# Reordering ScalarE's work in a mixer loop and moving one normalisation, in a one-core decoder layer

## What was changed

In the mixer group, on ScalarE: the third Tanh and the Exp of the recurrence move up behind the first two Tanhs; the Ln of the group norm moves from the slack after the first SiLU of `z` to between those two, and the one-element SiLU that reloaded the table is dropped; the Sqrt moves ahead of `from_T(4)`; `evac(g, 10)`, the evacuation of the next group's first projection, moves ahead of `from_T(8)`. On VectorE `tokens(2)` goes ahead of `weights(0)`. Before the expert loop, the scaling of `e` by its root mean square moves from GpSimd to VectorE, takes the gain `g_ple` with it, and the ScalarE, VectorE and TensorE waits there change: the row products `wrow` go to banks 7 and 6, behind `ers`, and the loop is entered behind `rows` and `wrow`. In `gate_out` an operation with three inputs becomes one with two.

```diff
--- before.py
+++ after.py
@@ -414,10 +414,10 @@
         pe_mid = Steps(sem("pe_mid"), ["st", "pT", "route"] + [f"ht{i}" for i in range(4)] + ["cum", "ht4", "ht5"]
                        + [f"e{j}" for j in range(8)] + ["erms", "rows", "wrow"])
         act_mid = Steps(sem("act_mid"), ["sqf0", "sqf1", "st"] + [f"sqf{j}" for j in range(2, 6)] + ["pT", "sqf6", "sqf7", "rsq"]
-                        + [f"hi{i}" for i in range(4)] + ["exp", "hi4", "hi5"] + [f"e{j}" for j in range(8)] + ["erl", "wrow", "ers"])
+                        + [f"hi{i}" for i in range(4)] + ["exp", "hi4", "hi5"] + [f"e{j}" for j in range(8)] + ["ers", "wrow"])
         dve_mid = Steps(sem("dve_mid"), [n for j in range(8) for n in (f"x2_{j}", f"xf{j}", f"acc{j - 1}") if n != "acc-1"]
                         + ["acc7", "rsF", "M", "dsub", "pick0", "wAB", "steps", "rows"])
-        e_sum, e_norm = sem("e_sum"), sem("e_norm")
+        e_sum = sem("e_sum")
         tok_f32, tok_lo = sem("tok_f32"), sem("tok_lo")
         accf = back[0][:]
         acce = Gs[:, 0:T]
@@ -703,9 +703,6 @@
                     pool.wait_ge(e_sum, j)
                 ins = eng.tensor_copy(acce, sq[:, 0, :]) if j == 0 else eng.tensor_tensor(acce, acce, sq[:, j, :], ALU.add)
                 ins.then_inc(e_sum, 1)
-            pool.wait_ge(act_mid.sem, act_mid.at("ers"))
-            for k in range(KC):
-                eng.tensor_tensor(eT[:, k, :], eT[:, k, :], rs2, ALU.mult).then_inc(e_norm, 1)
 
 
         @block.scalar
@@ -825,13 +822,14 @@
                     if j == 0:
                         act.wait_ge(lru_tail.sem, lru_tail.at(g, 0))
                     ch.tell(act_f(zs[:, j, :], bP[(5 + j) % 2][:, 0:T], ACT.Silu), proj_free, 6 + j)
-                    if j == 0 and not first:
-                        ch(act_f(rsg, rsg, ACT.Ln, bias=EPS, scale=1.0 / 256))
-                        ch(act_f(gl[:, 0:1], rsg[:, 0:1], ACT.Silu))
 
                 act.wait_ge(Y_ready.sem, Y_ready.at(g, 1))
                 ch(act_f(rr[:], bY[0][:, 0:T], ACT.Tanh, bias=par[:, ds(g + C_BA, 1)], scale=0.5))
                 ch.tell(act_f(ii[:], bY[1][:, 0:T], ACT.Tanh, bias=par[:, ds(g + C_BX, 1)], scale=0.5), Y_free, 1)
+                ch(act_f(TT[:], rr[:], ACT.Tanh, scale=kc2[:, 1, ds(g, 1)], bias=kc2[:, 1, ds(g, 1)]))
+                if not first:
+                    ch(act_f(rsg, rsg, ACT.Ln, bias=EPS, scale=1.0 / 256))
+                ch.tell(act_f(aS[:], rr[:], ACT.Exp, scale=kc2[:, 0, ds(g, 1)], bias=kc2[:, 0, ds(g, 1)]), lru_act, 1)
                 def decay_rows(c):
 
                     n = TOK[c][1]
@@ -846,26 +844,24 @@
                 decay_rows(1)
                 raw(7, gl[:])
                 decay(1)
-                ch(act_f(TT[:], rr[:], ACT.Tanh, scale=kc2[:, 1, ds(g, 1)], bias=kc2[:, 1, ds(g, 1)]))
-                ch.tell(act_f(aS[:], rr[:], ACT.Exp, scale=kc2[:, 0, ds(g, 1)], bias=kc2[:, 0, ds(g, 1)]), lru_act, 1)
                 raw(8, ga[:, ds(g, 1), :].rearrange("p o t -> p (o t)"))
                 decay_rows(2)
                 decay(2)
-                from_T(4, sprev[:], 256)
                 if not first:
                     root(g)
                 act.wait_ge(xdte_ready.sem, xdte_ready.at(g, 3))
                 act_f(bS, btok[0:3 * NS, 2, :], ACT.Copy).then_inc(stack_hi.sem, 1)
                 act_f(xS, xdte[0:3 * NS, 2, :], ACT.Copy).then_inc(stack_hi.sem, 1)
+                act.wait_ge(m2_ready.sem, m2_ready.at(g, 1))
+                ch.tell(act_f(TT[:], TT[:], ACT.Sqrt, scale=0.25), m_ready, 1)
+                from_T(4, sprev[:], 256)
                 from_T(5, sT[:, 0:4, :].rearrange("p b n -> p (b n)"), 512)
                 from_T(6, sT[:, 4:8, :].rearrange("p b n -> p (b n)"), 512)
                 raw(9, gb[:, ds(g, 1), :].rearrange("p o t -> p (o t)"))
-                act.wait_ge(m2_ready.sem, m2_ready.at(g, 1))
-                ch.tell(act_f(TT[:], TT[:], ACT.Sqrt, scale=0.25), m_ready, 1)
                 from_T(7, sT[:, 0:4, :].rearrange("p b n -> p (b n)"), 512)
-                from_T(8, sT[:, 4:8, :].rearrange("p b n -> p (b n)"), 512)
                 if not last:
                     evac(g, 10)
+                from_T(8, sT[:, 4:8, :].rearrange("p b n -> p (b n)"), 512)
                 ch.tell(act_f(gl[:], gl[:], ACT.Gelu_apprx_tanh), gelu_ready, 1)
                 ch(act_f(cv[1][:, 0:1], cv[1][:, 1:2], ACT.Silu))
                 act.wait_ge(y_done.sem, y_done.at(g, 1))
@@ -877,10 +873,10 @@
 
             evac(0, 0)
             evac(0, 1)
-            ch.enter(0, 14)
+            ch.enter(0, 13)
             group(0, True, False)
             with act.Fori(1, G - 1) as g:
-                ch.enter_second(g, 14)
+                ch.enter_second(g, 13)
                 group(g, False, False)
             ch.peel(G - 1)
             group(G - 1, False, True)
@@ -967,11 +963,11 @@
             for i in range(BT):
                 x_out(i, i + 1, X0[i], xq[0])
             act.wait_ge(pe_mid.sem, pe_mid.at("erms"))
-            ch.step(act_f(rs2, bank[6][:, 0:T], ACT.Ln, bias=EPS, scale=1.0 / D), act_mid, "erl")
+            ch(act_f(rs2, bank[6][:, 0:T], ACT.Ln, bias=EPS, scale=1.0 / D))
+            ch.step(act_f(rs2, rs2, ACT.Exp, scale=-0.5), act_mid, "ers")
             act.wait_ge(pe_mid.sem, pe_mid.at("wrow"))
-            ch(act_f(WABrow[:, 0, :], X0[1][:, 0:T], ACT.Copy))
-            ch.step(act_f(WABrow[:, 1, :], X0[0][:, 0:T], ACT.Copy), act_mid, "wrow")
-            ch.step(act_f(rs2, rs2, ACT.Exp, scale=-0.5), act_mid, "ers")
+            ch(act_f(WABrow[:, 0, :], bank[7][:, 0:T], ACT.Copy))
+            ch.step(act_f(WABrow[:, 1, :], bank[6][:, 0:T], ACT.Copy), act_mid, "wrow")
             ch(act_f(sg_T[:, 0, 0:1], WABrow[:, 0, 0:1], ACT.Silu))
             act.wait_ge(dve_mid.sem, dve_mid.at("steps"))
             n_loops = act.value_load(steps[0:1, NE + XSTEPS:NE + XSTEPS + 1], min_val=2, max_val=3)
@@ -1180,9 +1176,9 @@
                 small(g, 8)
                 tokens(1)
                 diff(1)
+                tokens(2)
+
                 weights(0)
-                tokens(2)
-
                 small(g, 9)
                 weights(1)
                 diff(2)
@@ -1385,13 +1381,17 @@
             ch.step(v.tensor_scalar(steps[:, NE + XSTEPS:NE + XSTEPS + 1], r_xe[0:1, NE - 1:NE], 1.0, float(NE // LS), ALU.min, ALU.add), dve_mid, "steps")
             ch(v.tensor_copy(rowid[:], cst[:, K_ROW:K_ROW + 1]))
             dve.wait_ge(pe_mid.sem, pe_mid.at("rows"))
-            ch(v.tensor_copy(ABrow[:, 0, :], bank[4][:, 0:T]))
-            ch.step(v.tensor_copy(ABrow[:, 1, :], bank[7][:, 0:T]), dve_mid, "rows")
+            ch(v.tensor_copy(ABrow[:, 0, :], bank[2][:, 0:T]))
+            ch.step(v.tensor_copy(ABrow[:, 1, :], bank[4][:, 0:T]), dve_mid, "rows")
             n_loops = dve.value_load(steps[0:1, NE + XSTEPS:NE + XSTEPS + 1], min_val=2, max_val=3)
             dve.sem_inc(cmb_done.sem, 4)
+            dve.wait_ge(act_mid.sem, act_mid.at("ers"))
+            for k in range(KC):
+                ch(v.scalar_tensor_tensor(out=eT[:, k, :], in0=eT[:, k, :], scalar=par[:, C_GPLE + k:C_GPLE + k + 1],
+                                          in1=rs2, op0=ALU.mult, op1=ALU.mult))
+            dve.wait_ge(act_mid.sem, act_mid.at("wrow"))
             dve.wait_ge(gathered.sem, BT)
             match_slots(lambda ins: ch.tell(ins, picked, 1))
-            dve.wait_ge(act_mid.sem, act_mid.at("wrow"))
             with dve.Fori(0, n_loops) as q:
                 ch.enter(q, 3 * LS + 6 * 2)
                 for j in range(LS):
@@ -1432,9 +1432,7 @@
 
             def gate_out(j):
                 dve.wait_ge(act_end.sem, act_end.at(f"sig{j}"))
-                dve.wait_ge(e_norm, j + 1)
-                ch(v.scalar_tensor_tensor(out=sgu, in0=sg[j % 2], scalar=par[:, C_GPLE + j:C_GPLE + j + 1], in1=eT[:, j, :],
-                                          op0=ALU.mult, op1=ALU.mult))
+                ch(v.tensor_tensor(sgu, sg[j % 2], eT[:, j, :], ALU.mult))
                 ch.step(v.tensor_tensor(xT[:, j, :], xT[:, j, :], sgu, ALU.add), dve_end, f"x4_{j}")
                 ch.step(v.tensor_scalar(xg[:, j, :], xT[:, j, :], par[:, C_GFIN + j:C_GFIN + j + 1], None, ALU.mult), dve_end, f"xg{j}")
 
@@ -1783,17 +1781,18 @@
             mm(bank[6][:, 0:T], ones, acce, start=True, stop=True).then_inc(pe_mid.sem, 1)
             for i in range(2):
                 for c, (t0, n) in enumerate(TK):
-                    ins = mm((bank[4], bank[7])[i][:, t0:t0 + n], ABs[0:n, i, c:c + 1].to_broadcast([n, P]), ident[0:n, 0:n], start=True, stop=True)
+                    ins = mm((bank[2], bank[4])[i][:, t0:t0 + n], ABs[0:n, i, c:c + 1].to_broadcast([n, P]), ident[0:n, 0:n], start=True, stop=True)
             ins.then_inc(pe_mid.sem, 1)
             pe.wait_ge(dve_mid.sem, dve_mid.at("wAB"))
-            pe.wait_ge(x_ready.sem, 2)
+            pe.wait_ge(act_mid.sem, act_mid.at("ers"))
             for i in range(2):
```

(8 more changed lines are left out.)

## The computation

```python
h = rmsnorm(x, g_mix);  proj = h @ w_in                  # 288 tokens (256 + 8*4), 1024 -> 10272
# branch a, for each of 8 blocks
r, i = sigmoid(u @ w_a + b_a), sigmoid(u @ w_x + b_x)
log_a = 8 * r * log_sigmoid(lam)
a, mult = exp(log_a), sqrt(-expm1(2 * log_a))            # then a scan of h = a*h + u*i*mult, times gelu(gate)
# branch b (SSD), for each of 8 groups: decay = exp(cum_q - cum_s), y = (C B^T * decay) x + C s_prev exp(cum),
#   new states, then y * silu(z) and an rmsnorm over the group
x = x + (sigmoid(ga) * (y_a @ w_lru) + sigmoid(gb) * (y_b @ w_ssd)) @ w_out
x = x + hier_moe(rmsnorm(x, g_ffn))                      # 16 experts, 2 a token, chosen in 4 groups of 4
e = rmsnorm(p @ w_ple_proj, g_ple)
x = x + sigmoid(rmsnorm(x, g_ple_gate) @ w_ple_gate) * e
y = rmsnorm(x, g_final)
```

## Where the time went without the edit

| what | before |
|---|---|
| median of 3 runs | 934.49 us (933.09 to 935.34) |
| profiled execution | 934.49 us, its span 932.7 us |
| busy: TensorE / VectorE / ScalarE / GpSimd | 92% / 59% / 49% / 19% of the span |
| table loads of ScalarE at L802, L864, L869, L870 | 8 each, 1283 ns one |
| table loads at L829, L830 | 7 each, 1283 ns one |
| TensorE waiting for ScalarE's state copies at L1579 | 3.9 us in 8 waits |
| TensorE waiting for VectorE's split weights at L1506 | 13.6 us in 14 waits |
| first matmul of the expert loop (L1810) | starts at 631.05 us |

### Profiler output for the unedited kernel

One profiled execution on the slowest core, in us unless ns is written; L12 is line 12 of the kernel. 1 busy time (PEld: TensorE's weight loads), 2 busy tenths in 40 slices (PEclk: granted clock), 3 DMA queues, 4 the chain that ended last, 5 costly groups with the idle time before them and its releaser, 6 DMA issues.

```text
span 932.7 us, 16529 instructions
## 1 busy us (share of the span) xinstructions
PE 857.1 (92%) x5345; PEld 652.3 (70%) x5345; DVE 550.7 (59%) x1037; ACT 459.2 (49%) x782; POOL 176.1 (19%) x228
## 2 busy tenths in 40 slices
PE   6679999999989999999959999889999999999996
PEld 4478989888979888888759997674434343434474
DVE  2676878787787878788764542464333242433544
ACT  2476786877778787878773321362111111111243
POOL 0033434252424325252300000142000000000000
PEclk9869999999999999999869999989999999999998
DMA  8137382827356372837275504956999999999501
GB/s 217 46 79 186 78 227 70 229 78 216 105 140 164 85 219 71 227 83 222 67 195 172 160 21 137 383 194 247 388 394 394 392 395 392 397 392 396 176 1 51
DMA packets 208602, 188.53 MB, mean 202 GB/s; under 512 B 8000, under 2 KB 166392, under 8 KB 208568
## 3 DMA queue, kind: packets, MB, share of 16 engines
q1 hardware_dynamic: 206116, 186.53, 62.0%
q10 hardware_dynamic: 2452, 1.57, 0.6%
HBM read 176.88 MB, written 11.21 MB: 202 GB/s over the span
## 4 chain that ended last, share of the span: by engine, by line
PE 72%; DVE 13%; ACT 6%; issue 6%; DMA 1%; DVEq 1%; ACTq 0%; SPq 0%
PE bank L1810 12%; PE bank L1506 6%; PE bank L1841 6%; PE bank L1507 6%; PE bank L1508 6%; PE bank L1673 5%; PE bank L1773 4%; PE bank L1702 3%; PE bank L1861 3%; PE bank L1579 3%; PE bank L1677 3%; PE bank L1767 2%; PE bank L1573 2%; DVE cv L1119 1%; DVE arena L1236 1%
## 5 line engine op out<-in xcount | busy, mean ns | idle before, releaser
L1506 PE MATMUL bank<-h_hi,whi 128*128 128x288 f32 x640 | 200.4, 313 | 13.7 <-DVE wlo L1054 13.6
L1507 PE MATMUL bank<-h_lo,whi 128*128 128x288 f32 x640 | 193.0, 302 | 0.0
L1508 PE MATMUL bank<-h_hi,wlo 128*128 128x288 f32 x640 | 192.4, 301 | 0.0
L1506 PEld LDWEIGHTS bank<-h_hi,whi 128*128 128x128 f32 x640 | 124.4, 194 | 23.5 <-DVE wlo L1054 17.4
L1401 DVE TENSOR_TENSOR xT<-xT,bank 128x288 f32<-128x288 f32 x128 | 49.5, 449 | 147.1 <-PE bank L1773 146.9
L1507 PEld LDWEIGHTS bank<-h_lo,whi 128*128 128x128 f32 x640 | 124.8, 195 | 0.8
L1054 DVE TENSOR_TENSOR wlo<-wb,whi 128x1024 fp32r<-128x1024 f32 x82 | 108.4, 1323 | 28.4 <-ACT whi L738 21.2
L1508 PEld LDWEIGHTS bank<-h_hi,wlo 128*128 128x128 f32 x640 | 124.5, 194 | 0.0
L738 ACT ACTIVATE whi<-wb 128x1024 fp32r<-128x1024 f32 x82 | 86.9, 1061 | 28.5 <-PE bank L1508 16.1
L981 ACT ACTIVATE Gs<-bank 128x512 f32<-128x512 f32 x16 | 9.6, 597 | 139.2 <-PE bank L1810 139.2
L1841 PE MATMUL bank<-wb,a_T 128*64 128x512 f32 x256 | 58.5, 598 | 4.7 <-DVE a_T L1410 4.7
(11 more groups left out here) (382 smaller groups left out, 1620.4 us busy)
## 6 DMA issues: line engine op xcount, KB each, us to landing
wb<-in_w SPq DMA_DIRECT2D x80, 1024.0 KB, 12.6
wb<-in_w_in SPq DMA_DIRECT2D x80, 512.0 KB, 4.0
wb3a<-in_w SPq DMA_DIRECT2D x16, 1024.0 KB, 12.6
arena<-in_state_ssd SPq DMA_DIRECT2D x16, 512.0 KB, 6.0
out_new_ssd_s<-arena SPq DMA_DIRECT2D x16, 512.0 KB, 5.7
wb<-in_w_br_ssd SPq DMA_DIRECT2D x16, 512.0 KB, 3.8
wb<-in_w_br_lru SPq DMA_DIRECT2D x8, 512.0 KB, 3.8
wb<-in_w_out SPq DMA_DIRECT2D x8, 512.0 KB, 4.2
```

The costliest lines, as they stand in the source:

```text
L1506: mm(bP[i % 2][:, 0:T], hi, h_hi[:, k, :], start=(k == 0), stop=False)
L1507: mm(bP[i % 2][:, 0:T], hi, h_lo[:, k, :], start=False, stop=False)
L1508: ins = mm(bP[i % 2][:, 0:T], lo, h_hi[:, k, :], start=False, stop=(k == KC - 1))
```

## Measured

New time over old: 1.047, so slower.

The changed kernel takes 978.37 us, median of 4 runs (975.36 to 981.59), where the kernel before takes 934.81 us (933.09 to 935.34, 4 runs). The ratio is 1.047, with a 95% interval of 1.0432 to 1.0508: 43.6 us slower.

A forecast was written before the change was run, and what follows sets the result against it. The prediction took TensorE to set the mixer's pace, with ScalarE's order deciding when its banks and weights are ready. It summed 934.5 + 31 (mixer groups) + 3.5 (before the expert loop) = 969 us, range 948 to 982.

The forecast's parts named there:

- The evacuation ahead of the last state copy costs 2.3 us a group: Mixer group: evac(g, 10) before from_T(8) delays the last state copy, so y_state(1) comes 2.3 us late, in 7 groups.
- Two table loads, the Ln and the moved activations ahead of the rounding, and the Sqrt ahead of the `sprev` copy: Mixer groups with the Ln: ScalarE's weight rounding and the copy TensorE wants come late, 3 us more a group.
- Of 7 x 2.3 + 7 x 3 = 37 us some are absorbed, so 31: Mixer, over eight groups: both latenesses sum to 37 us, some absorbed, so 31 us is taken.
- Before the expert loop 3.5 us: Ahead of the expert loop: Ln, loads, Exp, products and copies start it 3.5 us later; nothing is won back.
- The last stage saves 0.1 us at either end: Last stage: gate_out saves about 0.1 us at either end.
- The other side, 930 us, if the saved table load pays: Mixer: saved load and earlier recurrence shorten VectorE's chain behind y_state(1) by over 1.5 us a group; 930 us; faster: 0.06.

## Afterwards

### Why the prediction was right in its direction and range, and low by 9 us

The prediction was 969 us, slower, with a range of 948 to 982; measured were 978.37 us against 934.81 before. The main cause is the one named: in the mixer's groups ScalarE's new order makes copies late that TensorE waits for, so that TensorE's second `y_state` in a group, the product that reads the last copied states, starts 5.05 us later. What the prediction left out is TensorE's clock, in both of its terms. By the end of the mixer the changed kernel is 36.8 us behind (506.5 against 469.7 us), of 46.5 us between the two spans. Ahead of the expert loop 8.3 us more are lost. Another 1.4 us of the 46.5 stand in the routing ahead of that and aren't the change's: the gather starts 63.9 us behind the first output projection after and 62.5 before, but 63.5 to 64.0 us in four kernels that leave this part as it was.

**The evacuation ahead of the last state copy costs 2.3 us a group.** Right in its mechanism, slightly large. The evacuation can't start before the next group's first projection ends, so the copy that TensorE's second `y_state` reads ends late. With this swap alone that product starts 2.05 us later in its group, seven groups are 14.1 us longer, and the kernel takes 948.87 us against 935.45. Of the 2.0 us a group about 1.4 is wait, and the rest comes from groups with a longer stretch at half clock.

**Two table loads, the Ln and the moved activations ahead of the rounding, and the Sqrt ahead of the `sprev` copy (the copy that frees the bank of TensorE's next transposes) cost 3 us a group.** Right for the lateness: the first `y_state` starts 25.13 us into the group in place of 22.13. With this front part of the new order alone, which leaves the evacuation in its place, the kernel takes 955.08 us, 19.6 us more than before. There a group at full clock is 2.3 us longer, not 3.0 (54.66 against 52.37 us), and the last group alone gives 4.9 us, with TensorE at half clock for some 30 us from there on (24 us before). The placing also came out: counted from the group's start, the weight rounding was put at 239.5 and is at 239.7 (251.87 less the 12.18 us by which this group starts later), the `sprev` copy at 247.2 and is at 247.2 (259.40 less 12.18). The way was not only the one given, two waits in a row. With the Sqrt left where it was, the kernel still takes 949.73 us against 934.18: the first wait, 1.29 us, was then followed by about 3 us at half clock, which cost about 1.5 us and made the first `y_state` 2.87 us late without the Sqrt. What the Sqrt costs is thus mostly hidden behind the Ln's part. The loads, the moved Tanh and Exp and the swap on VectorE weren't tried apart from each other.

**Of 7 x 2.3 + 7 x 3 = 37 us some are absorbed, so 31.** Measured are 36.8 us by the end of the mixer, so the term was too small, and what failed is that it left out the clock. Something is absorbed. The two latenesses add within a group (3.00 + 2.05 = 5.05 us), as they sit in series on TensorE, but a group with only about 3 us at half clock is 4.4 us longer: a wait of 0.68 us for VectorE's split weights behind `y_state` is gone there, which was the slack. The groups with 7 to 10 us at half clock are 5.4 to 6.4 us longer. Over the six groups with the Ln this is about 6 us (an estimate, each one's growth less 4.4 us), and without it the mixer would end near the 31 us. No run held the clock at full speed in these groups; the cost is read from groups of one trace that differ in it. That the rest comes so near 31 is in part luck: the prediction named no slack, and its 2.3 us and its 3 us for the last group (2.0 measured) were too large.

**Before the expert loop 3.5 us.** The chain was right, Ln, second load, Exp, products, two copies, but the term was mis-sized: this part alone takes 943.12 us against 935.45, 7.7 us. It left out TensorE's clock. TensorE idles 2.46 us for the Exp; behind that its granted clock is 0.50, so the 12 row products take 2.85 in place of 1.50 us, and after a second wait the first 12 matmuls of the loop take 5.39 in place of 2.80 us. With filler matmuls in the two waits the clock stays at 1.00 and the same kernel takes 938.81 us, 3.4 us over before (2.3 to 5.1 by its interval), near the predicted 3.5; in the trace the loop's first matmul is then 4.25 us later than before, counted from the products ahead of this part. So 4.3 us of the 7.7 are clock, shown by taking it away. The expectation that the loop gives nothing back held: its last second-layer matmul is 46.6 us late, as was its first (925.6 and 689.8 against 879.0 and 643.2 us).

**The last stage saves 0.1 us at either end.** `gate_out`'s operation went from 0.518 to 0.458 us, and it stands in the chain that ended last twice before and once after. It is too small to be seen in the time.

**The other side, 930 us, if the saved table load pays.** It doesn't. What is won back behind the late products is 0.7 us a group and not over 1.5, and as much is won back with the evacuation moved alone, where no load is saved. ScalarE is busy 449.0 in place of 459.2 us, but the load saved had run in slack, while TensorE computed a projection; the two that remain for the Ln and the Exp now run where TensorE waits.

The parts nearly add up. The front part, the evacuation and the part ahead of the loop, each alone, cost 19.6, 13.4 and 7.7 us, 40.7 in all, of 43.6; the product of their ratios, 1.0226 x 1.0154 x 1.0091 = 1.048, lies in the interval of the whole, 1.0432 to 1.0508. The traces show that this is partly chance. In the seven groups the front part alone adds 15.2 and the evacuation alone 14.1 us, together 34.8: each alone uses the same 0.7 us of slack, and with both there is more half clock. Against that stands the last group, in which the front part alone loses 4.9 us and the whole change 2.0.

The Trainium skill, in "ScalarE: Activation LUTs", "Table sets: the hidden batching unit", counts one table load for Ln followed by Exp, as one set holds both. Here the Ln and the Exp behind it had a load each (at 246.39 and 248.22 us). The same page, under "What ACT_TABLE_LOAD costs", gives about 1283 ns for a load and 1380 ns more for a drain; the load agrees, 1.28 us, but no drain shows: a load that starts at 246.39 is followed by its activation at 247.68. By the measurement a switch costs 1.3 us here.

### What to carry to other kernels

An engine that is half idle can still hold the pace by its order: before moving work on it, look up for each output that it hands to the busiest engine when that engine asks for it, and put nothing ahead of it that itself waits for the busy engine. A table load is free in one place and costs its full length in another, so count where loads stand and not how many there are. Lateness in series on the busiest engine adds; discount it only for slack that the trace shows (here one wait of 0.68 us a group, which could be used once), and count the slow clock that can follow a new wait of TensorE.

### What the runs showed that was not expected

Behind waits of 1 to 2.5 us TensorE's granted clock often fell from 1.00 to 0.50, from 2.4 to 1.2 GHz, for 3 to 10 us. Not always: with the front part of the new order alone, five of seven groups had waits of 0.94 and 1.55 us and stayed at 1.00, while the kernel before, with waits of about 0.5 us there, had about 3 us at half clock in five of its seven. Why is open. That activity brings the full clock and its absence the half one fits the Trainium skill, "TensorE: Matmul & The Clock Gate", Part 1.

What it cost depended on what stood behind and on how long it lasted. Ahead of the expert loop, where TensorE alone sets the pace, it was 4.3 us once. In a mixer group about 3 us at half clock cost nothing: 52.33 us against 52.37 in the kernel before, and 53.70 against 53.70 with the evacuation moved and 3 filler matmuls in the wait of the second `y_state`. About 7 us cost 0.7 us there (54.4 us), and about 10 us cost 2.1 us in the changed kernel (58.78 us against 56.71). VectorE's and ScalarE's serial work behind `y_state` seems to leave room for a slower TensorE only up to a point.

Half-clock time in the mixer, from 110 us to its end, added up from windows of 2.5 us, was 24 us before and 52 us after.
